# Depthwise convolution wholly on TensorE, memory attention among the input products, norm sums about a partial mean: one stage of a three-layer block on one Trainium2 core

## The chip, the cores and the metric

The kernel runs on 1 core of one Trainium2 chip. The metric is the time of the whole program on the device in microseconds (us), the median of several executions.

## What is computed

256 tokens of 1024 floats go through three layers. The first mixes forgetting attention with a state-space model and ends in a mixture of 32 experts. The second, which the change touches, is

```python
u = x @ conv_w_in                        # 2 * 768 + 256 columns
a, gate = split(u[..., :1536], 2)        # 768 channels each
h = a * sigmoid(gate)
h = depthwise_conv(h, dw_w) + dw_b       # 31 taps, causal, each channel by itself
h = layer_norm(h, ln_g, ln_b)            # over the 768 channels
y_mix = silu(h)
y_mem = memory_attention(u[..., 1536:], mem_k, mem_v)   # 4 heads of 64, 256 memory rows
x = layer_norm(ALPHA * x + concat(y_mix, y_mem) @ w_o, ...)
x = layer_norm(ALPHA * x + moe(x), ...)  # 32 experts, 1024 -> 512 -> 1024, top 2
```

The third layer has causal attention in place of the convolution, and again a mixture of 32 experts. All is float32.

## The kernel before

Five instruction streams are written out by hand, one for each engine, and wait for each other through semaphores. `finish`/`after` are milestones of an engine in a fixed order. Every PSUM bank has a list of uses fixed in advance (`plan`, `use`); `open_bank` waits until the last use was read, `close_bank` tells that it is full, `read_out`/`evacuated` that it was copied.

Weights flow through a ring of six slots of 2 MB in SBUF (`ring`), filled by SyncE's queue strictly in the order of its program. A chunk of the second layer's projections (`c3`, `c0`, `c1`, `c2`, `w2o0`, `w2o1`, line 85) keeps its slot until a named product was done (`last_use`: the query product for `c3`, `conv` 1, 3 and 5 for `c0` to `c2`, `res2` 3 for both `w2o`). Behind each in the queue stands the load of an expert matrix into that slot (`FIRST_LOADS["e2"]`, line 89). So four expert matrices can arrive during the convolution stage, and two more and an extra one after the output projection.

An expert stage (`moe`, line 874 on) has 16 steps of two experts in the second and third layer. A step needs six matrices and frees their slots part by part.

The second layer's first half, on TensorE (lines 1256 to 1320): transposes of x (`turn_to_T`), the query product `qm2`, then six products `conv_in(n)`, each with 16 matmuls of 256 columns: `a` and `gate` for 128 channels. Each float32 matmul shows as two records in the trace. ScalarE takes `sigmoid(gate)` (`conv_gate`, line 1619), VectorE multiplies by `a` (`glu_in`, line 2324) into `hpad`. Of the six channel tiles, the first two (`VEC_TILES`) are convolved on VectorE, 31 steps for each tile (lines 2341 to 2351). The other four are convolved on TensorE: ScalarE and VectorE copy every tile into four shifted stacks (`stack_taps`, eight copies of 32 partitions on each engine), and TensorE does 8 windows x 4 strips of 32 channels against weights `tap_w`, which GpSimd makes from `tap_col` during the first expert stage. Between the tap steps VectorE takes the remaining `glu_in` and `stack_taps`. After the last tap VectorE runs its part of the memory attention `at2` (`attention`, line 1735), four units of two heads by 128 tokens. TensorE's part of the attention (line 787) issues in every round the scores of one unit, four pieces of other work (`between`, here one window of the depthwise product each), the product with the values (`pv`) of an earlier unit and the transposes (`pt`) of the one after it. Then come `mean` (6 matmuls with ones), a subtraction on VectorE and a square on ScalarE, `var` (6 matmuls), the square root on ScalarE, the reciprocal and the six scalings on VectorE, and six SiLU on ScalarE.

The output projection `res2` has four outputs of 128 tokens by 512 columns, each over eight channel tiles. The two tiles of the memory attention (`k` 6 and 7) come first for all four outputs, and then the six of the convolution, which wait for `conv_out`. Then follow the residual norm, the router and the experts.

Of the kernel before, what the change touches and what calls it, by code (L numbers as in the profile page):

```python
# [28 lines left out]
P = 128  # L29
D = 1024  # L30
# [27 lines left out]
VEC_TILES = 2  # L58
# [39 lines left out]
def _build(ctx, nc, ins, out):  # L98
# [77 lines left out]
    gatez = at(0, MT, T)  # L176
    hpad = at(2048, MT, PAD + T)
    conv = at(3840, MT, T)
    sq = at(5376, MT, T)
    stat = at(6912, 4, T)  # L180
    qT2 = at(8192, 2, T)
    yT = at(9216, KD, T)
    tap_w = at(11264, MT - VEC_TILES, STACK, WINDOWS, BLOCK)
    tap_id = sb("tap_id", [P, BLOCK])
    tap_col = sb("tap_col", [P, MT - VEC_TILES, STACK, WINDOWS])
    spans = [at(5376, 9, SPAN), at(9216, 5, SPAN), at(1536, 1, SPAN), at(8704, 1, SPAN)]
    span_at = [a[:, n, :] for a in spans for n in range(a.shape[1])]

    def stacked(n, m):
        return span_at[(n - VEC_TILES) * STACK + m]  # L190

# [163 lines left out]
    for n in range(MT):  # L355
        use(("conv", n), (0, 1, 2, 3, 6, 7)[n])
    plan_attention("at2", 4)
    for n in range(VEC_TILES, MT, 2):
        use2("depthwise", n)
    use2("mean")  # L360
    use2("var")
# [124 lines left out]
    def normed(ln, e):  # L486
# [5 lines left out]
        + ["e1_sum", "x2_0", "e1_sum1", "x2_1"] + [f"glu_in{n}" for n in range(MT)] + ["conv_done", "conv_off0", "conv_off2", "conv_off4", "conv_var"]  # L492
# [162 lines left out]
    def _(po):  # L655
# [78 lines left out]
        for a in spans:  # L734
            for cols in (slice(0, PAD), slice(SPAN - STACK, SPAN)):
                step(po.memset(a[:, :, cols], 0.0))
# [4 lines left out]
    def _(pe):  # L741
# [45 lines left out]
        def attention(name, heads, qT, kT, v, causal, forget=False, between=iter(())):  # L787
# [3 lines left out]
            for n in range(heads + LAG + 1):  # L791
# [13 lines left out]
                for _ in range(4):  # L805
                    next(between, None)
# [464 lines left out]
        def depthwise():  # L1271

            after(pe, "pool", "tap_w")
            for n in range(VEC_TILES, MT):
                for name in ("stacked", "stacked_too"):
                    pe.wait_ge(flag(name), (n - VEC_TILES + 1) * STACK * STACK // 2)
                b = plan[("depthwise", n - 1)][0] if n % 2 else open_bank(pe, "depthwise", n)
                for k in range(WINDOWS):
                    for m in range(STACK):
                        last = mm(psum[m * BLOCK:(m + 1) * BLOCK, b, n % 2 * T:(n % 2 + 1) * T], tap_w[:, n - VEC_TILES, m, k, :],  # L1280
                                  stacked(n, m)[:, k * STACK:k * STACK + T], start=(k == 0), stop=(k == WINDOWS - 1))
                    if n % 2 and k == WINDOWS - 1:
                        close_bank(last, "depthwise", n - 1)
                    yield
# [5 lines left out]
        for n in range(VEC_TILES, MT, 2):  # L1290
            evacuated(pe, "depthwise", n)
        after(pe, "vec", "conv_done")
        b = open_bank(pe, "mean")
        for k in range(MT):
            last = mm(psum[:, b, 0:T], ones[:, :], conv[:, k, :], start=(k == 0), stop=(k == MT - 1))
        close_bank(last, "mean")
        b = open_bank(pe, "var")
        for k in range(MT):
            if k % 2 == 0:
                pe.wait_ge(flag("conv_sq"), k // 2 + 1)  # L1300
# [3 lines left out]
        for p in range(2):  # L1304
            evacuated(pe, "at2", "pv", p)
        w = [chunk(pe, c, D) for c in ("w2o0", "w2o1")]
        for ks in (range(MT, KD), range(MT)):
            for n in range(4):
                th, hf = n // 2, n % 2
                if ks[0] == 0 and n == 3:  # L1310
                    first_tokens("e2", x_sb)
                b = open_bank(pe, "res2", n) if ks[0] else plan[("res2", n)][0]
                for k in ks:
                    if ks[0] == 0 and n == 0:
                        pe.wait_ge(flag("conv_out"), k + 1)
                    last = mm(psum[:, b, :], yT[:, k, th * P:(th + 1) * P], w[k // 4][:, k % 4, hf * 512:(hf + 1) * 512],  # L1316
                              start=(k == MT), stop=(k == MT - 1))
                if ks[0] == 0:
                    close_bank(last, "res2", n)
# [74 lines left out]
    def _(ac):  # L1394
# [215 lines left out]
        def stack_taps(n):  # L1610

            after(ac, "vec", f"glu_in{n}")
            for m in (0, 1):
                for g in range(STACK):
                    width = min(T, SPAN - PAD + g)
                    act(stacked(n, m)[g * BLOCK:(g + 1) * BLOCK, PAD - g:PAD - g + width],
                        hpad[m * BLOCK:(m + 1) * BLOCK, n, PAD:PAD + width], ACT.Copy).then_inc(flag("stacked"), 1)

        def conv_gate(n):
            full(ac, "conv", n)  # L1620
            step(act(gatez[:, n, :], psum[:, plan[("conv", n)][0], T:2 * T], ACT.Sigmoid))
            finish(ac, "act", f"conv_gate{n}")

        for n in range(MT):
            conv_gate(n)
            if n == VEC_TILES:
                after(ac, "pool", "spans")
            if n >= VEC_TILES:
                stack_taps(n)
        attention("at2", 4, yT[:, MT:KD, :])  # L1630
        for n in range(VEC_TILES, MT, 2):
            src = full(ac, "depthwise", n)
            for x in range(2):
                last = act(conv[:, n + x, :], src[:, x * T:(x + 1) * T], ACT.Identity, bias=V("dw_b")[:, n + x:n + x + 1])
            read_out(last, "depthwise", n)
        load_rows(1)
        for n in range(0, MT, 2):
            after(ac, "vec", f"conv_off{n}")
            act(sq[:, n:n + 2, :], conv[:, n:n + 2, :], ACT.Square).then_inc(flag("conv_sq"), 1)
        after(ac, "vec", "conv_var")  # L1640
        step(act(stat[:, 1, :], stat[:, 1, :], ACT.Sqrt))
        finish(ac, "act", "conv_std")
        for n in range(MT):
            ac.wait_ge(flag("conv_norm"), n + 1)
            act(yT[:, n, :], conv[:, n, :], ACT.Silu, bias=V("ln_b")[:, n:n + 1], scale=V("ln_g")[:, n:n + 1]).then_inc(flag("conv_out"), 1)
# [47 lines left out]
    def _(ve):  # L1693
# [194 lines left out]
        def moe(e):  # L1888
# [164 lines left out]
            if e == "e1":  # L2053
                taps = V("dw_w").rearrange("p (n k) -> p n k", n=MT)
                step(ve.memset(tap_col[:, :, :, :], 0.0))
                for g in range(STACK):
                    for m in range(STACK):
                        own = taps[m * BLOCK:(m + 1) * BLOCK, VEC_TILES:MT, g:TAPS:STACK]
# [259 lines left out]
        ve.memset(hpad[:, :, 0:PAD], 0.0)  # L2318
        src = full(ve, "qm2").rearrange("p (a t) -> p a t", a=2)
        read_out(ve.tensor_copy(qT2, src), "qm2")  # L2320
        tap = flag("conv_tap")
        dw = V("dw_w")

        def glu_in(n):
            after(ve, "act", f"conv_gate{n}")
            src = full(ve, "conv", n)
            read_out(tt(hpad[:, n, PAD:PAD + T], src[:, 0:T], gatez[:, n, :], ALU.mult), "conv", n)
# [3 lines left out]
        def stack_taps(n):  # L2331

            for m in (2, 3):
                for g in range(STACK):
                    width = min(T, SPAN - PAD + g)
                    ve.tensor_copy(stacked(n, m)[g * BLOCK:(g + 1) * BLOCK, PAD - g:PAD - g + width],
                                   hpad[m * BLOCK:(m + 1) * BLOCK, n, PAD:PAD + width]).then_inc(flag("stacked_too"), 1)

        for n in range(VEC_TILES):
            glu_in(n)  # L2340
        after(ve, "pool", "spans")
        for k in range(TAPS):
            if k % 7 == 0 and k:
                glu_in(VEC_TILES + k // 7 - 1)
                stack_taps(VEC_TILES + k // 7 - 1)
            for n in range(VEC_TILES):
                w = dw[:, n * TAPS + k:n * TAPS + k + 1]
                if k:
                    ve.wait_ge(tap, VEC_TILES * (k - 1) + n + 1)
                    stt(out=conv[:, n, :], in0=hpad[:, n, k:k + T], scalar=w, in1=conv[:, n, :], op0=ALU.mult, op1=ALU.add).then_inc(tap, 1)  # L2350
                else:
                    ts(conv[:, n, :], hpad[:, n, 0:T], w, V("dw_b")[:, n:n + 1], ALU.mult, ALU.add).then_inc(tap, 1)
        attention("at2", 4, ALU.mult, lambda h, th: HD ** -0.5, False)
        ve.wait_ge(tap, VEC_TILES * TAPS)
        tell("conv_done")

        src = full(ve, "mean")
        read_out(ts(stat[:, 0, :], src[:, 0:T], 1.0 / MIX, None, ALU.mult), "mean")
        evacuated(ve, "mean")
        for n in range(0, MT, 2):  # L2360
            step(tt(conv[:, n:n + 2, :], conv[:, n:n + 2, :], rows_over(stat[:, 0, :], 2), ALU.subtract))
            tell(f"conv_off{n}")
        src = full(ve, "var")
        read_out(ts(stat[:, 1, :], src[:, 0:T], 1.0 / MIX, 1e-5, ALU.mult, ALU.add), "var")
        evacuated(ve, "var")
        tell("conv_var")
# [155 lines left out]
```

## Time and profile before

| | us |
|---|---|
| median of 3 executions | 1739.04 |
| lowest and highest | 1738.47 and 1741.09 |
| span of the profiled execution (its page gives no further time of its own) | 1737.2 |

| engine | busy, share of the span |
|---|---|
| TensorE matmul | 1603.4 us, 92% |
| TensorE weight load | 800.6 us, 46% |
| VectorE | 520.8 us, 30% |
| ScalarE | 261.6 us, 15% |
| GpSimd | 29.0 us, 2% |

The second layer begins at 484 us of the span, and its experts at about 630 us. PE stands for TensorE, PEld for its weight loads, DVE for VectorE, ACT for ScalarE, SPq for SyncE's queue of transfers. Matmuls overlap, so the difference of two start times says more than the duration of one. PEclk is the granted clock of TensorE: 1.00 is 2.4 GHz and 0.50 is 1.2 GHz. A mean share is of little use for a change in one stage; read the order of events there.

### The profile page before, as it was taken

To read this page: it belongs to the slowest core of one execution; us is meant where nothing else is said; L and a number is where in the kernel's file an instruction comes from. 1 tells how busy PE (TensorE), PEld (TensorE's weight loads), DVE (VectorE), ACT (ScalarE), POOL (GpSimd) and SP (SyncE) were. 2 spreads that over 40 slices of the span, in tenths; PEclk is the share of its full clock that TensorE was granted. 3 is DMA by queue.
4 is the path that set the end of the run, shared out by engine and by line. 5 is a ranking of instruction groups with operands and counts; after the bars stand their busy time and mean duration, and the time that the engine had idled before them with its cause. 6 is when DMAs were issued, how large, how long until landed. Compare 5 with 4: busy or idle time off the path is not lost.

```text
span 1737.2 us, 30582 instructions
## 1 busy us (share of the span) xinstructions
PE 1603.4 (92%) x12469; PEld 800.6 (46%) x12477; DVE 520.8 (30%) x1187; ACT 261.6 (15%) x516; POOL 29.0 (2%) x73
## 2 busy tenths in 40 slices
PE   7998989976788999999999999898999999999996
PEld 5486755643466453334333333674443343333332
DVE  7986333110028352111111111313541121111112
ACT  2304010000014320011010100223211010101010
POOL 4000000100000000000000000000000000000000
PEclk9998999998889999999999999998999999999999
DMA  6323559999983079999999999732489999999995
GB/s 245 146 98 145 230 204 382 422 421 421 423 328 116 25 274 415 421 423 422 422 421 422 422 422 424 323 107 88 171 317 421 422 422 422 421 422 422 422 422 235
DMA packets 79349, 570.25 MB, mean 328 GB/s; under 512 B 8865, under 2 KB 12337, under 8 KB 14385
## 3 DMA queue, kind: packets, MB, share of 16 engines
q1 hardware_dynamic: 75312, 561.14, 78.8%
q10 hardware_dynamic: 3968, 8.17, 1.4%
q8 instruction: 48, 0.79, 0.2%
q14 instruction: 21, 0.16, 0.0%
HBM read 568.22 MB, written 1.05 MB: 328 GB/s over the span
## 4 chain that ended last, share of the span: by engine, by line
PE 58%; DMA 30%; DVE 7%; issue 2%; ACT 1%; SPq 1%; ACTq 1%; DVEq 0%; PEldq 0%
DMA space<-in_e_up 20%; PE psum L1012 18%; DMA space<-in_e_down 10%; PE psum L1051 9%; PE psum L773 6%; PE psum L781 5%; PE psum L1064 4%; PE psum L929 3%; PE psum L836 2%; PE psum L1360 2%; PE psum L1316 2%; DVE space L2350 1%; PE psum L1142 1%; PE psum L825 1%; PE psum L797 1%
## 5 line engine op out<-in xcount | busy, mean ns | idle before, releaser
L1012 PE MATMUL psum<-space 128*32 (+1 forms) x5056 | 523.8, 566 | 55.2 <-DMA space<-in_e_up 44.8
L1012 PEld LDWEIGHTS psum<-space 128*32 128x32 f32 x5056 | 168.4, 113 | 395.6 <-issue 381.4
L1051 PE MATMUL psum<-space 128*32 128x512 f32 (+1 forms) x2304 | 257.2, 597 | 8.6 <-DMA space<-in_e_down 8.6
L2012 DVE TENSOR_TENSOR space<-space,psum 128x512 f32<-128x512 f32 (+1 forms) x40 | 25.4, 635 | 584.4 <-PE psum L1012 584.4
L1064 PE MATMUL psum<-space 128*128 128x512 f32 x320 | 150.3, 612 | 0.0
L773 PE MATMUL psum<-xT,space 128*128 128x256 f32 x640 | 144.9, 389 | 4.3 <-ACT xT L1670 2.1
L1051 PEld LDWEIGHTS psum<-space 128*32 128x32 f32 x2304 | 72.5, 110 | 163.8 <-issue 163.8
L773 PEld LDWEIGHTS psum<-xT,space 128*128 128x128 f32 x640 | 124.6, 196 | 23.5 <-issue 5.8
L1064 PEld LDWEIGHTS psum<-space 128*128 128x128 f32 x320 | 54.2, 189 | 96.8 <-issue 72.1
L2019 DVE COPY space<-psum 128x512 f32<-128x512 f32 x40 | 27.7, 692 | 233.9 <-PE psum L1051 233.9
L929 PE MATMUL psum<-space,xT 128*128 128x128 bf16 x1024 | 89.4, 219 | 0.0
L1478 ACT ACTIVATE space<-psum 128x512 f32<-128x512 f32 (+1 forms) x40 | 22.2, 555 | 418.5 <-PE psum L1012 418.4
L929 PEld LDWEIGHTS psum<-space,xT 128*128 128x128 bf16 x1024 | 68.0, 98 | 27.2 <-issue 26.8
L1440 ACT ACTIVATE space<-psum 128x512 f32<-128x512 f32 x43 | 25.7, 597 | 356.6 <-PE psum L929 267.7
L929 PE MATMUL psum<-space,PT_buf 128*128 128x128 bf16 x512 | 70.4, 219 | 0.0
L781 PE MATMUL psum<-space,xT 128*128 128x512 f32 (+1 forms) x160 | 62.9, 551 | 0.2 <-PE psum L1168 0.2
L1971 DVE COPY space<-psum 128x512 f32<-128x512 f32 x43 | 29.7, 691 | 109.8 <-PE psum L929 78.4
L1484 ACT ACTIVATE space<-psum 128x512 f32<-128x512 f32 x40 | 23.9, 597 | 235.1 <-PE psum L1051 235.1
L781 PEld LDWEIGHTS psum<-space,xT 128*128 128x128 f32 x160 | 30.2, 190 | 30.7 <-issue 29.4
L929 PEld LDWEIGHTS psum<-space,PT_buf 128*128 128x128 bf16 x512 | 39.4, 98 | 0.0
L916 PE MATMUL psum<-space 128*128 128x128 f32 x288 | 35.8, 278 | 0.2 <-DVE space L1950 0.2
L916 PEld LDWEIGHTS psum<-space 128*128 128x128 f32 x288 | 33.5, 192 | 4.0 <-issue 4.0
(360 smaller groups left out, 1336.2 us busy)
## 6 DMA issues: line engine op xcount, KB each, us to landing
space<-in_e_up SPq DMA_DIRECT2D x160, 1024.0 KB, 20.5
space<-in_e_down SPq DMA_DIRECT2D x160, 1024.0 KB, 20.5
space<-in_e_gate SPq DMA_DIRECT2D x156, 1024.0 KB, 21.0
space<-in_stream SPq DMA_DIRECT2D x25, 2048.0 KB, 15.9
rows<-in_rows ACTq DMA_DIRECT2D x9, 512.0 KB, 8.2
rows<-in_e_gate SPq DMA_DIRECT2D x4, 1024.0 KB, 26.4
space<-in_stream SPq DMA_DIRECT2D x2, 1024.0 KB, 8.4
x_sb<-in_x SPq DMA_DIRECT2D x2, 512.0 KB, 4.1
```

Source lines behind the costliest of these rows:

```text
L773: last = mm(psum[:, b, n * T:(n + 1) * T], w[:, k, c * P:(c + 1) * P], rhs[:, k, :], start=(k == 0), stop=(k == K - 1))
L781: last = mm(psum[:, b, 0:c1 - c0], lhs[:, k0 + k, th * P:(th + 1) * P], w[:, k, c0:c1], start=(start and k == 0), stop=(stop and k == K - 1))
L836: last = mm(psum[:, b, n * T:(n + 1) * T], w[:, k, c * P:(c + 1) * P], rhs[:, k, :], start=(k == 0), stop=(k == K - 1))
L916: last = mm(psum[:, (4, 7)[half], k * P:(k + 1) * P], tok[:, th, (4 * half + k) * P:(4 * half + k + 1) * P], S[:, par, th, :], start=(th = ...
L929: last = mm(psum[:, (4, 7)[half], k * P:(k + 1) * P], parts[n][th][:, cols], S_half[:, par, th, :], start=(n == 0 and th == 0), stop=(n == ...
L1012: last = mm(psum[r, 5 + g, 0:FW], xg[:, u, k, r], w, start=(k == 0), stop=(k == KD - 1))
L1051: last = mm(psum[r, (4, 7)[half], :], hT[:, f, r], w, start=(f == 0), stop=(f == F - 1))
L1064: last = mm(psum[:, 2 * th + half, :], SwT[:, th * P:(th + 1) * P], og[:, half * 512:(half + 1) * 512], start=False, stop=False, skip_grou ...
L1316: last = mm(psum[:, b, :], yT[:, k, th * P:(th + 1) * P], w[k // 4][:, k % 4, hf * 512:(hf + 1) * 512], start=(k == MT), stop=(k == MT - 1))
L1360: return mm(psum[:, b, :], yT[:, k, th * P:(th + 1) * P], w3o[k // 4][:, k % 4, hf * 512:(hf + 1) * 512], start=not started, stop=(k == MT ...
L1971: ve.tensor_copy(xg[:, par, 4:8, :], psum[:, 7, :].rearrange("p (k c) -> p k c", k=4)).then_inc(flag("moe_xgB"), 1)
L2019: ve.tensor_copy(og[:, 512:1024], psum[:, 7, :]).then_inc(flag("moe_outB"), 1)
```

## The change

All six tiles are convolved on TensorE, and the tap loop on VectorE is gone. The memory attention comes first on all engines, right after the query product: between its units TensorE issues the `conv_in` products, two pieces of two matmuls in each of the first four rounds and four in the last three. The rest of `conv_in` follows with the depthwise product of tile n - 2 behind the input product of tile n. The depthwise products of tiles 4 and 5 stand behind the sum of the first four tiles (`head_mean`). Their mean is subtracted from all six tiles; `mean` is then the mean of what is left, and the variance comes as the mean of squares less its square. Three of the four memory parts of `res2` are issued between these, one between `mean` and `var`. `tap_w` grows from four tiles to six, `hpad` becomes a ring of three tiles without padding, `gatez` a ring of two.

```diff
-VEC_TILES = 2
+HEAD_TILES = 4
     for n in range(MT):
-        use(("conv", n), (0, 1, 2, 3, 6, 7)[n])
+        use(("conv", n), n % 2)
     plan_attention("at2", 4)
-    for n in range(VEC_TILES, MT, 2):
-        use2("depthwise", n)
-    use2("mean")
-    use2("var")
+    for n, bank in ((0, 6), (2, 7), (4, 6), (5, 7)):
+        use(("depthwise", n), bank)
+    use(("head_mean",), 0)
+    use(("mean",), 1)
+    use(("var",), 0)
 # GpSimd: six tiles of tap_w, two memsets of all stacks
-        for tile in range(MT - VEC_TILES):
+        for tile in range(MT):
 # TensorE
-                for _ in range(4):
+                for _ in range(fill(n)):
                     next(between, None)
         def conv_in(n):
             w = chunk(pe, f"c{n // 2}", 512)
-            to_T(w, (2 * (n % 2), 2 * (n % 2) + 1), ("conv", n), xT)
-        for n in range(MT):
-            conv_in(n)
+            yield from to_T_steps(w, (2 * (n % 2), 2 * (n % 2) + 1), ("conv", n), xT, KD, 2)
+        def depthwise(n):
+            pe.wait_ge(flag("stacked"), (n + 1) * STACK * STACK // 2)
+            pe.wait_ge(flag("stacked_too"), (n + 1) * STACK * STACK // 2)
...
+            for k in range(WINDOWS):
+                for m in range(STACK):
+                    last = mm(psum[m * BLOCK:(m + 1) * BLOCK, b, half * T:(half + 1) * T], tap_w[:, n, m, k, :],
+                              stacked(n, m)[:, k * STACK:k * STACK + T], start=(k == 0), stop=(k == WINDOWS - 1))
+        def convolution():
+            for n in range(MT):
+                yield from conv_in(n)
+                if n == 2:
+                    after(pe, "pool", "tap_w")
+                if n >= 2:
+                    depthwise(n - 2)
+                    yield
         attention("at2", 4, qT2, lambda p: mem_k[:, p, :], lambda s, h: mem_v[:, s, h * HD:(h + 1) * HD], False,
-                  between=depthwise())
+                  between=convolution(), fill=lambda n: 2 if n < 4 else 4)
...
+        evacuated(pe, "depthwise", 0)
+        evacuated(pe, "depthwise", 2)
+        open_bank(pe, "head_mean")
+        close_bank(sums(("head_mean",), conv, range(HEAD_TILES)), "head_mean")
+        depthwise(4)
+        project_mem(0)
+        depthwise(5)
+        project_mem(1)
+        project_mem(2)
+        after(pe, "vec", "conv_off0")
+        after(pe, "vec", "conv_off2")
         b = open_bank(pe, "mean")
...
         close_bank(last, "mean")
+        project_mem(3)
         b = open_bank(pe, "var")
...
-        for ks in (range(MT, KD), range(MT)):
-            for n in range(4):
...
+        for n in range(4):                       # res2: only the six convolution tiles are left
+            for k in range(MT):
 # ScalarE
-        for n in range(MT):
-            conv_gate(n)
-            if n >= VEC_TILES:
-                stack_taps(n)
-        attention("at2", 4, yT[:, MT:KD, :])
+        attention("at2", 4, memT2, {4: lambda: conv_gate(0), 5: first_taps, 6: lambda: conv_gate(1)})
+        stack_taps(1)
+        for n in range(2, MT):
+            conv_gate(n)
+            stack_taps(n)
+            if n == 4:
+                take_depthwise(0)
+        take_depthwise(2)
 # VectorE
-        for k in range(TAPS):
...
-            for n in range(VEC_TILES):
...
-                    stt(out=conv[:, n, :], in0=hpad[:, n, k:k + T], scalar=w, in1=conv[:, n, :], op0=ALU.mult, op1=ALU.add).then_inc(tap, 1)
-        attention("at2", 4, ALU.mult, lambda h, th: HD ** -0.5, False)
+        attention("at2", 4, ALU.mult, lambda h, th: HD ** -0.5, False)
+        for n in range(MT):
             glu_in(n)
+            stack_taps(n)
+        m_head, m_rest, rstd, m_sq = (stat[:, n, :] for n in (0, 2, 1, 3))
+        src = full(ve, "head_mean")
+        read_out(ts(m_head, src[:, 0:T], 1.0 / (HEAD_TILES * P), None, ALU.mult), "head_mean")
+        for n in range(0, HEAD_TILES, 2):
+            step(tt(conv[:, n:n + 2, :], conv[:, n:n + 2, :], rows_over(m_head, 2), ALU.subtract))
+        for n in range(HEAD_TILES, MT):
+            read_out(stt(out=conv[:, n, :], in0=src[:, 0:T], scalar=V("dw_b")[:, n:n + 1], in1=m_head, op0=ALU.add, op1=ALU.subtract),
+                     "depthwise", n)
...
+        step(tt(m_sq, m_rest, m_rest, ALU.mult))
+        read_out(stt(out=rstd, in0=src[:, 0:T], scalar=1.0 / MIX, in1=m_sq, op0=ALU.mult, op1=ALU.subtract), "var")
         tell("conv_var")
+        for n in range(0, MT, 2):
+            last = counted(tt(conv[:, n:n + 2, :], conv[:, n:n + 2, :], rows_over(m_rest, 2), ALU.subtract))
         after(ve, "act", "conv_std")
-        step(ve.reciprocal(stat[:, 1, :], stat[:, 1, :]))
+        step(ve.reciprocal(rstd, rstd))
```

## Rows read from the trace of the kernel before

**Rows 1.** The page, part 4: shares of the chain that ended last.

```profile
PE 58%; DMA 30%; DVE 7%; issue 2%; ACT 1%; SPq 1%; ACTq 1%; DVEq 0%; PEldq 0%
```

**Rows 2.** The chain in time, 484 to 640 us: start us, us, what.

```profile
484.40 4.31 issue
...
583.62 22.32 PE psum L1316 x52
```

**Rows 3.** The chain in time, one step late in the second layer's experts.

```profile
902.26 25.50 DMA space<-in_e_up
```

**Rows 4.** Instructions in time, TensorE: start, us, engine, line, shapes, count, [idle before <-releaser].

```profile
543.99 0.70 PE L797 MATMUL psum<-mem_k,space 64*128 64x256 f32 x4
544.62 1.93 PE L1280 MATMUL psum<-space 128*32 128x256 f32 x32
546.48 0.70 PE L797 MATMUL psum<-mem_k,space 64*128 64x256 f32 x4
...
556.18 1.22 PE L797 MATMUL psum<-mem_k,space 64*128 64x256 f32 x4 [7.13 <-DVEq L1760]
557.33 2.91 PE L1280 MATMUL psum<-space 128*32 128x256 f32 x32
...
566.30 0.66 PE L814 MATMUL psum<-PT_buf,mem_v 128*64 128x128 f32 x8
...
567.47 1.93 PE L1280 MATMUL psum<-space 128*32 128x256 f32 x32
...
575.90 2.83 PE L1295 MATMUL psum<-space,ones 128*128 128x256 f32 x12 [1.01 <-issue]
580.79 2.83 PE L1301 MATMUL psum<-space,ones 128*128 128x256 f32 x12 [2.06 <-ACT space L1639]
```

**Rows 5.** The same, VectorE.

```profile
502.65 0.69 DVE L2320 COPY space<-psum 128x512 f32<-128x512 f32 x1 [10.52 <-PE psum L773]
...
523.84 0.42 DVE L2327 TENSOR_TENSOR space<-psum,space 128x256 f32<-128x256 f32 x1 [0.84 <-ACTq L505]
...
555.29 0.69 DVE L1757 TENSOR_SCALAR rows<-psum 128x512 f32<-128x512 f32 x1
...
558.74 0.60 DVE L1774 TENSOR_SCALAR rows<-rows,small 128x256 f32<-128x256 f32 x2
...
579.23 2.37 DVE L2361 TENSOR_TENSOR space<-space 128x512 f32<-128x512 f32 x3
583.66 0.42 DVE L2364 TENSOR_SCALAR space<-psum 128x256 f32<-128x256 f32 x1 [2.06 <-PE psum L1301]
584.66 1.75 DVE L2368 RECIPROCAL space<-space 128x256 f32<-128x256 f32 x1 [0.58 <-ACTq L505]
586.45 2.10 DVE L2370 TENSOR_TENSOR space<-space 128x256 f32<-128x256 f32 x6
```

**Rows 6.** The same, ScalarE.

```profile
523.37 0.38 ACT L1621 ACTIVATE space<-psum 128x256 f32<-128x256 f32 x1 [6.52 <-PE psum L773]
524.42 3.48 ACT L1616 ACTIVATE space<-space 32x254 f32<-32x254 f32 x8 [0.66 <-DVEq L505]
...
573.36 0.84 ACT L1634 ACTIVATE space<-psum,vec 128x256 f32<-128x256 f32 x2
...
586.91 3.06 ACT L1645 ACTIVATE space<-space,vec 128x256 f32<-128x256 f32 x6 [0.93 <-DVE space L2370]
```

**Rows 7.** Stretches: A:B length, busy of PE, PEld, DVE, ACT, POOL, PEclk, DMA share, GB/s.

```profile
549.00:556.00 7.00, 0.05 (x4) 0.00 (x0) 6.58 (x19) 4.59 (x9) 0.00 (x0) 0.75 0.25 105
556.00:558.00 2.00, 1.82 (x12) 0.93 (x16) 1.28 (x2) 1.08 (x4) 0.00 (x0) 0.50 0.00 0
558.00:560.00 2.00, 2.00 (x28) 0.83 (x20) 1.89 (x5) 1.11 (x5) 0.00 (x0) 0.66 0.00 0
...
630.00:634.00 4.00, 4.00 (x39) 3.58 (x42) 2.76 (x10) 0.60 (x1) 0.00 (x0) 1.00 0.51 207
...
493.00:498.00 5.00, 4.93 (x12) 3.98 (x13) 0.00 (x0) 1.00 (x1) 0.00 (x0) 0.51 1.01 426
```

More of the change, by code:

```diff
@@ L174, in _build, with mixed2 @@
     P_buf = rows[:, :, :].rearrange("p a (b t) -> p (a b) t", b=4)
[L176 to L181, printed above, removed]
+    conv = at(0, MT, T)
+    qT2 = at(1536, 2, T)
+    memT2 = at(2048, 2, T)
+    gatez = at(2560, 2, T)
+    stat = at(2560, 4, T)
+    hpad = at(3584, 3, T)
+    spans = at(4608, 4 * STACK, SPAN)
+    sq = at(4608 + 2 * STACK * SPAN, MT, T)
+    convT2 = at(9216, MT, T)
     yT = at(9216, KD, T)
-    tap_w = at(11264, MT - VEC_TILES, STACK, WINDOWS, BLOCK)
+    tap_w = at(9216, MT, STACK, WINDOWS, BLOCK)
     tap_id = sb("tap_id", [P, BLOCK])
-    tap_col = sb("tap_col", [P, MT - VEC_TILES, STACK, WINDOWS])
-    spans = [at(5376, 9, SPAN), at(9216, 5, SPAN), at(1536, 1, SPAN), at(8704, 1, SPAN)]
-    span_at = [a[:, n, :] for a in spans for n in range(a.shape[1])]
+    tap_col = sb("tap_col", [P, MT, STACK, WINDOWS])
+    eps = small[:, 14:15]
     def stacked(n, m):
-        return span_at[(n - VEC_TILES) * STACK + m]
+        return spans[:, n % 4 * STACK + m, :]
+    def mixed2(k):
+        return convT2[:, k, :] if k < MT else memT2[:, k - MT, :]
     qT3 = at(0, MT, T)
@@ L733, in _ @@
         po.wait_ge(flag("moe_sum_ready"), 1)
-        for a in spans:
-            for cols in (slice(0, PAD), slice(SPAN - STACK, SPAN)):
-                step(po.memset(a[:, :, cols], 0.0))
+        for cols in (slice(0, PAD), slice(SPAN - STACK, SPAN)):
+            step(po.memset(spans[:, :, cols], 0.0))
         finish(po, "pool", "spans")
@@ L785, in to_tok, with attention @@
             return last
-        def attention(name, heads, qT, kT, v, causal, forget=False, between=iter(())):
+        def attention(name, heads, qT, kT, v, causal, forget=False, between=iter(()), fill=lambda n: 4):
             nbuf, buf = buffers(name)
@@ L1269, in _ @@
         evacuated(pe, "memv")
[L1271 to L1284, printed above, removed]
@@ L1286, in _ @@
-        attention("at2", 4, qT2, lambda p: mem_k[:, p, :], lambda s, h: mem_v[:, s, h * HD:(h + 1) * HD], False,
-                  between=depthwise())
-        for n in range(VEC_TILES, MT, 2):
-            evacuated(pe, "depthwise", n)
-        after(pe, "vec", "conv_done")
+        attention("at2", 4, qT2, lambda p: mem_k[:, p, :], lambda s, h: mem_v[:, s, h * HD:(h + 1) * HD], False,
+                  between=convolution(), fill=lambda n: 2 if n < 4 else 4)
+        for p in range(2):
+            evacuated(pe, "at2", "pv", p)
@@ new lines, in _, with project_mem, sums @@
+        w2o = [chunk(pe, c, D) for c in ("w2o0", "w2o1")]
+        def project_mem(n):
+            th, hf = n // 2, n % 2
+            b = open_bank(pe, "res2", n)
+            for k in (6, 7):
+                mm(psum[:, b, :], mixed2(k)[:, th * P:(th + 1) * P], w2o[1][:, k % 4, hf * 512:(hf + 1) * 512],
+                   start=(k == MT), stop=False)
+        def sums(name, src, ks):
+            b = plan[name][0]
+            for k in ks:
+                last = mm(psum[:, b, 0:T], ones[:, :], src[:, k, :], start=(k == 0), stop=(k in (HEAD_TILES - 1, MT - 1)))
+            return last
@@ L1295, in _ @@
             last = mm(psum[:, b, 0:T], ones[:, :], conv[:, k, :], start=(k == 0), stop=(k == MT - 1))
         close_bank(last, "mean")
+        project_mem(3)
         b = open_bank(pe, "var")
         for k in range(MT):
-            if k % 2 == 0:
-                pe.wait_ge(flag("conv_sq"), k // 2 + 1)
+            pe.wait_ge(flag("conv_sq"), (1, 1, 2, 2, 3, 4)[k])
             last = mm(psum[:, b, 0:T], ones[:, :], sq[:, k, :], start=(k == 0), stop=(k == MT - 1))
         close_bank(last, "var")
-        for p in range(2):
-            evacuated(pe, "at2", "pv", p)
@@ L1306, in _ @@
-        w = [chunk(pe, c, D) for c in ("w2o0", "w2o1")]
-        for ks in (range(MT, KD), range(MT)):
-            for n in range(4):
[L1309 to L1319, printed above, removed]
+        for n in range(4):
+            th, hf = n // 2, n % 2
+            if n == 3:
+                first_tokens("e2", x_sb)
+            for k in range(MT):
+                if n == 0:
+                    pe.wait_ge(flag("conv_out"), k + 1)
+                last = mm(psum[:, plan[("res2", n)][0], :], mixed2(k)[:, th * P:(th + 1) * P],
+                          w2o[k // 4][:, k % 4, hf * 512:(hf + 1) * 512], start=False, stop=(k == MT - 1))
+            close_bank(last, "res2", n)
@@ L1612, in stack_taps @@
             after(ac, "vec", f"glu_in{n}")
+            if n >= 4:
+                full(ac, "depthwise", 0)
             for m in (0, 1):
@@ L2317, in _ @@
         take_T("x2T")
-        ve.memset(hpad[:, :, 0:PAD], 0.0)
+        step(ve.memset(eps, 1e-5))
         src = full(ve, "qm2").rearrange("p (a t) -> p a t", a=2)
         read_out(ve.tensor_copy(qT2, src), "qm2")
-        tap = flag("conv_tap")
-        dw = V("dw_w")
         def glu_in(n):
@@ L2331, in stack_taps @@
         def stack_taps(n):
+            if n >= 4:
+                full(ve, "depthwise", 0)
             for m in (2, 3):
@@ L2353, in _ @@
-        attention("at2", 4, ALU.mult, lambda h, th: HD ** -0.5, False)
-        ve.wait_ge(tap, VEC_TILES * TAPS)
-        tell("conv_done")
+            stack_taps(n)
+        m_head, m_rest, rstd, m_sq = (stat[:, n, :] for n in (0, 2, 1, 3))
+        src = full(ve, "head_mean")
+        read_out(ts(m_head, src[:, 0:T], 1.0 / (HEAD_TILES * P), None, ALU.mult), "head_mean")
+        evacuated(ve, "head_mean")
+        for n in range(0, HEAD_TILES, 2):
+            step(tt(conv[:, n:n + 2, :], conv[:, n:n + 2, :], rows_over(m_head, 2), ALU.subtract))
+            tell(f"conv_off{n}")
@@ L2357, in _ @@
+        for n in range(HEAD_TILES, MT):
+            src = full(ve, "depthwise", n)
+            read_out(stt(out=conv[:, n, :], in0=src[:, 0:T], scalar=V("dw_b")[:, n:n + 1], in1=m_head, op0=ALU.add, op1=ALU.subtract),
+                     "depthwise", n)
+            evacuated(ve, "depthwise", n)
+            tell(f"conv_off{n}")
         src = full(ve, "mean")
-        read_out(ts(stat[:, 0, :], src[:, 0:T], 1.0 / MIX, None, ALU.mult), "mean")
+        read_out(ts(m_rest, src[:, 0:T], 1.0 / MIX, None, ALU.mult), "mean")
```

59 lines of the change are left out of this document (30 added, 29 removed).

## The prediction

> **What bounds the kernel now.** I read the shares of the chain first: TensorE holds 58% of it, transfers 30%, VectorE only 7% [rows 1]. The change is in one stage, so the second view is the chain in time. It runs up to the output projection, whose 52 records take 22.32 us, or 0.429 us each, without a break [rows 2]. Late in the experts it runs through transfers, 25.50 us of each step [rows 3]. That late part cannot hide a delay of this stage: the six slots and the extra one are filled before the experts start, and then the stream itself waits for TensorE to free a slot. The share of the transfer engines is 0.00 at 556 to 560 us and 0.51 at 630 to 634 us, where the last of the matrices that had room come in [rows 7]. So the second layer's experts and all behind them shift with the moment at which the six convolution tiles can enter the projection.
>
> The third view is the timeline of each engine between two fixed points. The first is 502.65 us, when VectorE copies the finished query product [rows 5]; nothing ahead of it on TensorE changes. The second is the start of the convolution part of the projection. The memory part is 4 outputs x 2 tiles x 2 records = 16 records of 0.429 us = 6.9 us behind 583.5 us [rows 2], so it ends at 590.35. The distance is 87.7 us. In it TensorE was kept waiting by the taps on VectorE once for 7.13 us [rows 4], and the clock fell: the granted clock was 0.75 in the mean of that stretch and 0.50 after it, so 32 depthwise records took 2.91 us and the scores 1.22 us instead of 1.93 and 0.70 [rows 4, 7]. Together that is 7.1 + 1.5 us. 1.01 us ahead of `mean` and 2.06 us ahead of `var` are the other gaps [rows 4]. The whole that a perfect order could save is therefore about 11.7 us.
>
> **The work that the change puts there.** An input product takes 6.52 + 0.38 = 6.90 us from one sigmoid to the next [rows 6], six of them 41.4 us, as before. The attention's scores take 0.63 us each from start to next start (543.99 to 544.62), a pair of value product and transposes 1.17 us (566.30 to 567.47), so four of each 7.2 us, also as before [rows 4]. Half a depthwise tile takes 1.86 us from start to next start (544.62 to 546.48) [rows 4], a whole one 3.73. Two more tiles add 7.5 us. The new sum of four tiles has 8 records; 12 take 2.83 us [rows 4], so it adds 1.8 us. `mean`, `var` and the memory part of the projection have the same 2.65, 2.83 and 6.9 us. The old order closes with these prices: 41.4 + 7.2 + 14.9 + 2.65 + 2.83 + 6.9 + 11.7 = 87.6 us of the 87.7. TensorE's work grows by 9.3 us, and 11.7 - 9.3 = 2.4 us is the most that could be gained with no gap at all.
>
> The Trainium skill, TensorEngine Tiling (Array Packing), section Tiling Modes, says that a change of tiling mode drains TensorE. By that rule an unbroken tile is cheaper than two halves, since the new order has 6 blocks of such products for the 8 before. In the rows half a tile takes 1.86 us, and eight groups of four at the pace of an input product (6.90 us / 32) would take 1.73; if the 0.13 us between them is that drain, six whole tiles cost 21.6 us and not 22.4, and the sum below would be 0.8 us shorter. No row shows a whole tile without a break.
>
> **The gaps that are left.** (a) The attention now starts right after the query product and waits for its copy: 0.69 us and the signal, 0.8 us; before, the input products hid it. (b) Inside the attention I let every engine run through the new order. The first unit's probabilities are ready 4.05 us after VectorE takes the scores (555.29 to 559.34) [rows 5]; with scores from 503.5 to 504.2 and the second unit's scores taken in between, that is at 508.7. TensorE wants them at 510.5, after three scores and three fills of 1.73 us. Later rounds have as much room, and the `between` work needs its first stacked tile at 531, when ScalarE has it since 524. No gap there. (c) Adding up 502.65 + 0.8 + 7.2 + 41.4 + 4 x 3.73 gives 567.0 for the end of depthwise tile 3. The sum `head_mean` wants both pairs copied by ScalarE, which has the stacking of tile 5 in front: the last input product ends 3.73 us earlier at 563.2, then come sigmoid and product until 564.2 (523.37 to 524.3), eight stacking copies of 3.48 us and the copies of 0.84 us [rows 5, 6], to 568.7. TensorE waits 1.8 us. (d) From 568.8: sum 1.8, tile 4 3.73, memory part 1.72, tile 5 3.73, two memory parts 3.44, `mean` 2.65, memory part 1.72, `var` 2.83. That is 590.4. The subtractions of the first mean, the squares and the small square on VectorE lie beside these 21.6 us and are at least 1 us ahead of each use. If one were late, the price would be its 0.42 to 0.79 us a time.
>
> (e) After `var` the path is bare. Before, 3.3 us passed from its end (583.6) to the start of the first SiLU (586.91), all of it beside the memory part of the projection. Now this part has been spent. VectorE has 0.42 us for the variance, then three subtractions of together 2.37 us that stand ahead of the reciprocal in its queue (the square root of ScalarE fits beside them), 1.75 us for the reciprocal, and then scaling and SiLU, which start 0.46 us apart (586.45, 586.91) [rows 5, 6]. The subtractions take the place of a wait of 0.58 us, so SiLU starts 3.3 + 1.85 = 5.15 us after `var`, and its first output comes some 0.6 us later. That is a gap of 5.8 us; TensorE goes on at 596.2. The following tiles come every 0.51 us and are taken every 0.86 us, so they do not hold it.
>
> The difference is 596.2 - 590.35 = 5.9 us later.
>
> (f) A gap of 5.8 us touches the clock. After the gap of 7.13 us it was at half rate, 1.2 GHz, in 556 to 558 and came back in the next stretch [rows 7]; the loss was 1.5 us. After the 4.31 us of "issue" at 484.40 [rows 2] and the transposes, 493 to 498 us ran at 0.51 [rows 7], a loss of some 2.5 us; the gaps of 1 and 2 us left it at full rate. I take 2.0 us, between the two losses; the bounds are 0 and 2.8.
>
> Costs at nothing: the larger `tap_w` (GpSimd is idle through the first experts and has some 130 us), the larger tap columns on VectorE (beside the transfers that bound the first experts), the loads into the slots of `c0` to `c2`, which start up to 20 us later but end before 575, well ahead of the experts. If that cover failed, one matrix of 2 MB is 5 us. What goes from VectorE, 60 tap steps of 24 us, is on the path only by the 7.13 us.
>
> **Sum.** 5.9 + 2.0 = 7.9 us later. The profiled execution would go from 1737.2 to 1745.1; the median lies 1.84 us above that span, so 1739.04 + 7.9 = 1746.9 us.
>
> **Rivals.** A. The attention is not covered. Two pieces in each of the first rounds last 1.73 us, while a unit occupies VectorE for over 2 us (0.69 for the scaling, as much for the maximum, 0.60 for the probabilities, and the reciprocal) [rows 5]. If each of four rounds then waits 0.8 us, it is 3.2 us more and 1750 us. For it: probabilities come only 1.8 us before they are wanted. Against it: that slack is there already in the first round, and the last three rounds have double filling. B. The clock holds through the 5.8 us and a tile is as cheap as 3.45 us (sixteen groups at the input product's pace): 5.9 - 6 x 0.28 = 4.2 us, 1743.2 us. Against it: both gaps of 4.3 and 7.1 us cost the clock. C. Not slower: the stream of expert weights decides the end of the second layer, since its last steps are 25.50 us transfers [rows 3], and it takes up the delay. It would do so if its requests ran from a fixed time; place: the blocks that follow `res2` 3; price: all 7.9 us; it decides as soon as the stream has no pause before the first freed slot. Result 1739 us. Against it are the pauses in rows 7, and the requests wait in SyncE's queue behind `res2` 3 itself. D. Gain: every gap closes, 1739 - 2.4 = 1736.6, within the bound of no change.
>
> **Chances.** Forecast 64%, A 14%, B 9%, C 7%, D 2%, a gain from something I do not see 4%. A measurement can tell 0.2%, 3.5 us, from no change. Slower by more: forecast, A and half of B, 0.82. Within it: the other half of B, C and D, 0.14. Faster by more: 0.04. The range goes from 1741 (B and another 2 us saved) to 1751 (A, and the larger loss of the clock); it leaves out C, D and the gain.
>
> **What would show it.** The scores of `at2` start at about 503.5 us and the last input product ends near 563; there is no wait over 0.5 us between. `head_mean` has a wait of 1 to 2 us for ScalarE. The largest new sign is a wait of 5 to 6 us ahead of the convolution part of the projection, released by ScalarE's SiLU, with a clock of 0.50 in the stretch behind it, and three subtractions on VectorE between variance and reciprocal. The first router product moves by 7 to 9 us, and the distance from there to the end stays. I am wrong if whole tiles take under 3 us, if the input products among the attention are slower than 6.90 us, or if the distance from the router to the end changes by over 2 us.

## The result, and the profile after

The changed kernel takes 1745.91 us (median of 7 executions, 1740.27 to 1750.44), the one before 1738.47 us in the same series (7 executions, 1735.23 to 1741.09). The ratio is 1.0044, 95% interval 1.0029 to 1.0060: the change made the kernel slower by 5 to 10 us. The forecast was 1746.9 us.

The profiled execution has a span of 1744.2 us, 7.0 us over that of before. TensorE has 54% of the chain, transfers 31%, VectorE 9% (against [rows 1]).

The lines of the changed kernel that answer to [rows 4], from the timeline of TensorE. One input product with its depthwise tile goes from 531.02 to 541.71, the sum of four tiles waits 2.02 us for ScalarE, and the convolution part of the projection (L1350) waits 5.40 us for it.

```profile
502.23 0.70 PE L802 MATMUL psum<-mem_k,space 64*128 64x256 f32 x4 [0.86 <-DVE space L2367]
502.86 1.99 PE L841 MATMUL psum<-xT,space 128*128 128x256 f32 x8
504.78 0.70 PE L802 MATMUL psum<-mem_k,space 64*128 64x256 f32 x4
...
531.02 3.66 PE L1279 MATMUL psum<-space 128*32 128x256 f32 x64
534.61 7.17 PE L841 MATMUL psum<-xT,space 128*128 128x256 f32 x32
541.71 3.66 PE L1279 MATMUL psum<-space 128*32 128x256 f32 x64
...
563.10 3.66 PE L1279 MATMUL psum<-space 128*32 128x256 f32 x64
568.79 1.96 PE L1316 MATMUL psum<-space,ones 128*128 128x256 f32 x8 [2.02 <-ACT space L1666]
...
587.62 2.75 PE L1340 MATMUL psum<-space,ones 128*128 128x256 f32 x12
595.77 17.17 PE L1350 MATMUL psum<-space 128*128 128x512 f32 x36 [5.40 <-ACT space L1692]
```

The same kernel, VectorE, against [rows 5]: the copy of the query product, and the tail behind `var` (variance, reciprocal, scaling, first SiLU). The three subtractions stand between the variance and the reciprocal.

```profile
501.48 0.69 DVE L2367 COPY space<-psum 128x512 f32<-128x512 f32 x1 [8.20 <-PE psum L778]
...
590.50 0.42 DVE L2414 SCALAR_TENSOR_TENSOR space<-psum,space 128x256 f32<-128x256 f32 x1 [3.51 <-PE psum L1340]
591.07 1.90 DVE L2419 TENSOR_TENSOR space<-space 128x512 f32<-128x512 f32 x3
592.88 1.75 DVE L2421 RECIPROCAL space<-space 128x256 f32<-128x256 f32 x1
594.66 2.10 DVE L2424 TENSOR_TENSOR space<-space 128x256 f32<-128x256 f32 x6
```

The same kernel, stretches around that wait, in the columns of [rows 7]: TensorE stands still from 590.4 to 595.8 us, and its clock is 1.2 GHz in 596 to 598 us.

```profile
590.00:594.00 4.00, 0.38 (x2) 0.00 (x0) 3.36 (x5) 1.79 (x2) 0.00 (x0) 1.00 0.00 0
594.00:596.00 2.00, 0.23 (x1) 0.23 (x2) 1.97 (x5) 0.88 (x2) 0.00 (x0) 0.83 0.00 0
596.00:598.00 2.00, 2.00 (x3) 0.94 (x4) 0.76 (x3) 2.00 (x5) 0.00 (x0) 0.50 0.00 0
598.00:600.00 2.00, 2.00 (x5) 0.79 (x4) 0.00 (x0) 1.46 (x2) 0.00 (x0) 0.82 0.04 8
```

The chain of the changed kernel, in time, at the first full expert step and late in the experts (against [rows 3]).

```profile
640.59 13.87 PE psum L1017 x128
...
909.50 25.50 DMA space<-in_e_up
```

In the kernel before, the same first step begins in its chain at

```profile
633.60 13.87 PE psum L1012 x128
```

That is 6.99 us earlier, and the spans differ by 7.0 us. Nothing was given back behind the stage.

The books of the stage use one distance throughout: from VectorE's copy of the query product to the first record of the convolution part. It is 590.35 - 502.65 = 87.7 us before and 595.77 - 501.48 = 94.3 us after. To these 6.6 us comes the clock: 36 records take 17.17 us where they take 15.61 us in the kernels below in which the clock held, 1.6 us more. Against it stands a start of the stage that was 1.2 us earlier in this execution (501.48 against 502.65): the query product took 7.15 us and not 9.55. That is not shown to be the change's doing, since the kernel with one window below has the same order there and took 9.38 us. 6.6 + 1.6 - 1.2 = 7.0 us, the difference of the spans.

### The profile page after: what moved, and what is told of

It is laid out like the page before. It is cut to its first block, busy times and chain, and to the rows that moved or that the text cites. A ratio compares the mean times of both kernels' runs of the same rounds, so it can differ in the third digit from the quotient of the medians.

```text
span 1744.2 us, 30845 instructions
## 1 busy us (share of the span) xinstructions
PE 1612.9 (92%) x12612; PEld 804.2 (46%) x12613; DVE 504.6 (29%) x1147; ACT 268.3 (15%) x533; POOL 32.3 (2%) x69
## 4 chain that ended last, share of the span: by engine, by line
PE 54%; DMA 31%; DVE 9%; issue 2%; ACT 1%; SPq 1%; ACTq 1%; POOL 0%; DVEq 0%; PEldq 0%; POOLq 0%
DMA space<-in_e_up 31%; PE psum L1017 19%; PE psum L1056 7%; PE psum L841 5%; PE psum L778 4%; PE psum L1069 4%; PE psum L786 3%; PE psum L934 3%; PE psum L1393 2%; PE psum L1350 1%; DVE space L2263 1%; PE psum L1279 1%; PE psum L802 1%; PE psum L830 1%; PE psum L819 1%
## 5 line engine op out<-in xcount | busy, mean ns | idle before, releaser
L778 PE MATMUL psum<-xT,space 128*128 128x256 f32 x448 | 101.3, 388 | 4.2 <-ACT xT L1717 1.9
L1069 PEld LDWEIGHTS psum<-space 128*128 128x128 f32 x320 | 54.2, 189 | 96.5 <-issue 71.8
L778 PEld LDWEIGHTS psum<-xT,space 128*128 128x128 f32 x448 | 86.7, 195 | 17.7 <-issue 5.6
L841 PE MATMUL psum<-xT,space 128*128 128x256 f32 x256 | 59.7, 384 | 0.0
L841 PEld LDWEIGHTS psum<-xT,space 128*128 128x128 f32 x256 | 47.1, 190 | 9.9 <-issue 4.2
```

Of the source, the lines that this page charges most:

```text
L778: last = mm(psum[:, b, n * T:(n + 1) * T], w[:, k, c * P:(c + 1) * P], rhs[:, k, :], start=(k == 0), stop=(k == K - 1))
L841: last = mm(psum[:, b, n * T:(n + 1) * T], w[:, k, c * P:(c + 1) * P], rhs[:, k, :], start=(k == 0), stop=(k == K - 1))
L1069: last = mm(psum[:, 2 * th + half, :], SwT[:, th * P:(th + 1) * P], og[:, half * 512:(half + 1) * 512], start=False, stop=False, skip_grou ...
```

## The experiments

Every kernel was timed against the one before on the same chip. The distance and the wait are from its own profile, one for each kernel; the ratio and the median are from all its executions.

| kernel | distance, us | wait ahead of the convolution part, us | ratio to before, 95% interval | median, us |
|---|---|---|---|---|
| before | 87.7 | none | | 1737 to 1738.5 |
| changed | 94.3 | 5.40 | 1.0044 (1.0029 to 1.0060) | 1745.9 |
| memory parts behind `var` | 88.4 | none | 0.9999 (0.9988 to 1.0009) | 1737.2 |
| one mean over six tiles | 87.4 | none | 0.9997 (0.9985 to 1.0009) | 1737.0 |
| one window for tiles 4, 5 | 88.2 | 5.40 | 1.0009 (0.9995 to 1.0023) | 1738.5 |
| subtractions earlier | 92.9 | 4.04 | 1.0040 (1.0025 to 1.0056) | 1744.4 |
| products in the gap | 94.3 | 1.08 | 1.0037 (1.0019 to 1.0055) | 1741.9 |
| attention ahead alone | 80.0 | none | 0.9952 (0.9939 to 0.9966) | 1729.1 |
| and one memory part between | 78.3 | none | 0.9937 (0.9920 to 0.9955) | 1726.0 |
| and one more ahead of `mean` | 78.0 | 0.52 | 0.9935 (0.9909 to 0.9960) | 1724.9 |

**Memory parts behind `var`.** From the changed kernel:

```diff
-        project_mem(0)
         depthwise(5)
-        project_mem(1)
-        project_mem(2)
...
         close_bank(last, "mean")
-        project_mem(3)
...
         close_bank(last, "var")
+        for n in range(4):
+            project_mem(n)
```

> The changed kernel with one thing moved: all four memory parts of the output projection stand behind `var`, none among the depthwise tiles and the means. My theory (the loss comes from a bare tail: nothing is left to run beside variance, reciprocal and SiLU, and the clock falls in the gap): the wait of 5.4 us ahead of the convolution part goes, about 0.5 us appears ahead of `mean`, the clock stays at 1.00; from the copy of the query product to the start of the convolution part 89.1 us instead of 94.3, and with the clock 6.5 to 7 us less in all, about 1739 us, no different from the kernel before. Rival (the 9.3 us of added TensorE work are the loss, wherever the memory parts stand): 94 us between the two points and about 1746 us.

The wait is gone, and the 0.5 us expected ahead of `mean` did not appear. The tail starts at 580.7, where `var` ends, and the first output of SiLU is there at some 586.1 (it starts at 585.48 and takes 0.6 us). The memory parts cover this and end 1.3 us later:

```profile
577.98 2.75 PE L1336 MATMUL psum<-space,ones 128*128 128x256 f32 x12
580.57 7.03 PE L1309 MATMUL psum<-space 128*128 128x512 f32 x16
587.44 15.61 PE L1348 MATMUL psum<-space 128*128 128x512 f32 x36
```

The granted clock is 1.00 throughout, and 36 records take 15.61 us. The distance fell by 5.9 us with every product still there, to 88.4 where 89.1 was expected, and the loss in time is gone. The rival falls.

**One mean over six tiles.** From the changed kernel, on TensorE; ScalarE copies tiles 4 and 5 too, and VectorE has the three steps of before:

```diff
-        evacuated(pe, "depthwise", 0)
-        evacuated(pe, "depthwise", 2)
-        open_bank(pe, "head_mean")
-        close_bank(sums(("head_mean",), conv, range(HEAD_TILES)), "head_mean")
         depthwise(4)
-        project_mem(0)
         depthwise(5)
-        project_mem(1)
-        project_mem(2)
+        for n in (0, 2, 4, 5):
+            evacuated(pe, "depthwise", n)
...
+        for n in range(4):
+            project_mem(n)
```

> The changed kernel with the third part undone: all six tiles copied by ScalarE, one mean over six tiles, subtraction, squares, `var`, then all four memory parts, as in the kernel before; the convolution stays wholly on TensorE with the attention ahead. My theory: `mean` starts some 73 us behind the query product's copy; 87.2 us from there to the convolution part (before: 87.7), no gap over 1 us behind `var`, clock at 1.00: about 1738 us, equal to before and 8 us under the changed kernel. Rival (the partial mean hides two waits and so helps; the loss is in the two added tiles): over 94 us and 1746 us or more.

Measured: 87.4 us. The waits that the partial mean was put in for come back, 0.80 ahead of `mean` and 2.05 ahead of `var`, and it is 6.9 us shorter all the same:

```profile
571.80 2.83 PE L1317 MATMUL psum<-space,ones 128*128 128x256 f32 x12 [0.80 <-ACT space L1651]
576.68 2.83 PE L1323 MATMUL psum<-space,ones 128*128 128x256 f32 x12 [2.05 <-ACT space L1673]
579.34 7.03 PE L1308 MATMUL psum<-space 128*128 128x512 f32 x16
586.21 15.61 PE L1335 MATMUL psum<-space 128*128 128x512 f32 x36
```

Together with the first experiment: of these 6.9 us, 1.0 us (88.4 - 87.4) is the partial mean itself, and 5.9 us is where the memory parts stand.

**Attention ahead alone.** From the kernel before; on TensorE the input products go into the attention as in the change, and ScalarE's order follows:

```diff
-        use(("conv", n), (0, 1, 2, 3, 6, 7)[n])
+        use(("conv", n), n % 2)
...
 # VectorE
+        attention("at2", 4, ALU.mult, lambda h, th: HD ** -0.5, False)
         for n in range(VEC_TILES):
             glu_in(n)
         after(ve, "pool", "spans")
         for k in range(TAPS):
...
-        attention("at2", 4, ALU.mult, lambda h, th: HD ** -0.5, False)
```

> The kernel before with one part of the change alone: memory attention ahead among the input products on all engines (and the banks for that); two tiles stay on VectorE, the mean and the order behind it are as before. My theory (the wait of 7.1 us and the low clock came from VectorE doing the taps ahead of the attention, and go without moving the taps): `mean` starts 65 to 66 us behind the query product's copy, the convolution part 80 us behind it (before: 87.7), about 1731 us. Rival (the taps on VectorE, 24 us beside 12 us of stacking, then end last and hold `mean`): 83 us or more, 1734 us or more. Rival 2 (the input products lose time among the attention): over 85 us.

TensorE goes from the last input product through four tiles to `mean` with a wait of 1.01 us, and the taps on VectorE end beside it:

```profile
554.13 10.57 PE L1272 MATMUL psum<-space 128*32 128x256 f32 x192
565.71 2.83 PE L1301 MATMUL psum<-space,ones 128*128 128x256 f32 x12 [1.01 <-issue]
```

```profile
559.32 2.46 DVE L2355 SCALAR_TENSOR_TENSOR space<-space,vec 128x256 f32<-128x256 f32 x6
```

The last six tap steps end at 561.8, 3.9 us ahead of `mean`. The distance is 80.0 us, 7.7 us less than before, and the kernel is faster by 6 to 11 us. Both rivals fall. The step from here to one mean over six tiles (80.0 to 87.4) is the price of the two tiles on TensorE: 7.4 us, of which 2 x 3.59 us are the tiles themselves.

**One memory part between `mean` and `var`.** From the kernel above, with the memory part of the projection cut into four pieces:

```diff
         close_bank(last, "mean")
+        project_mem(0)
...
         close_bank(last, "var")
+        for n in range(1, 4):
+            project_mem(n)
```

> The same with one of the four memory parts between `mean` and `var`, where 2.1 us were idle. My theory: the three that are left (5.2 us) still cover the 3.3 us to the first SiLU, so 1.7 us less than the kernel with the attention ahead alone: 78.3 us between the two points, about 1729 us. Rival (cover behind `var` is too short with three): a new wait ahead of the convolution part and no gain over it.

78.3 us. The wait ahead of `var` is 0.33 us and there is none behind it, so three parts cover the tail. The two intervals overlap; by the time alone it is not shown to beat the one above, by the profile's distance it does by 1.7 us.

```profile
562.52 2.83 PE L1313 MATMUL psum<-space,ones 128*128 128x256 f32 x12 [1.00 <-issue]
565.18 1.88 PE L1308 MATMUL psum<-space 128*128 128x512 f32 x4
567.40 2.83 PE L1320 MATMUL psum<-space,ones 128*128 128x256 f32 x12 [0.33 <-ACT space L1651]
570.06 5.31 PE L1308 MATMUL psum<-space 128*128 128x512 f32 x12
575.21 15.61 PE L1331 MATMUL psum<-space 128*128 128x512 f32 x36
```

**And one more ahead of `mean`.** `project_mem(0)` ahead of the waits for the copies, `project_mem(1)` between, two behind `var`.

> The kernel before with the attention ahead, one memory part ahead of `mean`, one between `mean` and `var`, two behind `var`. My theory: the wait of 1.0 us ahead of `mean` goes, and 3.4 us behind `var` no longer cover the 3.9 us to the first output of SiLU, so a wait of 0.4 to 0.5 us comes back: 77.8 us between the two points against 78.3, 1725.5 us, in the time no difference from the one with three behind. Rival (two parts are as good as three): 77.3 us and no wait. Rival 2 (the cover is far too short): over 79 us.

78.0 us, and the wait that two parts leave is 0.52 us:

```profile
572.70 3.60 PE L1305 MATMUL psum<-space 128*128 128x512 f32 x8
576.82 15.72 PE L1332 MATMUL psum<-space 128*128 128x512 f32 x36 [0.52 <-ACT space L1658]
```

This is the clearest sight of the rule of this stage: the tail behind `var` needs some 3.9 us of other work. Here that is 572.87, where `var` ends, to 576.82. It gets three parts, two or none, and the wait is 0, 0.5 or (with the subtractions in the tail) 5.4 us. In the time the two last kernels are alike; either beats the one before and the changed one.

**One window for tiles 4 and 5.** From the changed kernel, which then leaves out seven eighths of the convolution of these two tiles:

```diff
-            for k in range(WINDOWS):
+            windows = range(WINDOWS if n < HEAD_TILES else 1)
+            for k in windows:
...
```

> The changed kernel with one of eight windows for the depthwise products of tiles 4 and 5, so seven eighths of the convolution are left out for 256 of the 768 channels. It measures what a tile costs on the path. My theory (TensorE is the bound of the stage up to `var`, a whole tile holds it 3.6 us): 56 of 64 records less in each of two tiles, 6.3 us less from the query product's copy to the convolution part (88.0 instead of 94.3), about 1739.5 us. Rival (VectorE's chain of means and subtractions holds `mean`, so products taken away turn into waits): a new wait ahead of `mean` and under 4 us less.

88.2 us, 6.1 us less, and no new wait up to `var`: products taken away on TensorE come out of the distance in full. A tile left whole goes as `x64` in 3.59 us, one window as below:

```profile
571.60 0.64 PE L1280 MATMUL psum<-space 128*32 128x256 f32 x8
...
590.65 18.57 PE L1351 MATMUL psum<-space 128*128 128x512 f32 x36 [5.40 <-ACT space L1693]
```

The wait of 5.40 us is untouched, and here the clock cost 18.57 - 15.61 = 3.0 us behind it.

**Subtractions earlier.** The loop of three subtractions goes from behind `tell("conv_var")` to behind the square of the mean.

> The changed kernel with the three subtractions of the remaining mean right behind the square of the mean, beside `var`, and not between variance and reciprocal. My theory: the wait of 5.4 us ahead of the convolution part shrinks by 1.3 us to 4.1 us (the square root of ScalarE then holds the reciprocal for 0.6 us), 93.0 us between the two points, 1744.5 us. Rival (the reciprocal and SiLU alone make the gap): no change of the wait. It is open whether the granted clock still falls; if it does not, another 1.7 us go.

As expected in the profile: a wait of 4.04 us and 92.9 us. The time (1744.4 us) cannot tell this from the changed kernel, since 1.4 us is under 0.1%. The clock fell all the same, 0.59 and 0.56 in the two stretches behind the wait:

```profile
594.00:596.00 2.00, 2.00 (x4) 0.84 (x3) 0.43 (x2) 1.98 (x5) 0.00 (x0) 0.59 0.00 0
596.00:598.00 2.00, 2.00 (x4) 0.85 (x3) 0.00 (x0) 1.15 (x1) 0.00 (x0) 0.56 0.03 8
```

**Products in the gap.** From the changed kernel:

```diff
         close_bank(last, "var")
+        idle_products(7, 20)
```

> The changed kernel with 20 bf16 products of zeros behind `var`, into a bank that nobody reads. My theory of the clock (it fell because TensorE stood still ahead of the convolution part): the products take 4.3 us of the 5.4 us, the convolution part starts at the same distance of 94.3 us, the granted clock stays at 1.00 behind it, and its first 36 records take 15.5 us instead of 17.2: 1.7 us less, 1744 us. Rival (the clock falls at this place for another reason, or the new products only push the others): 17.2 us again, or a start over 95 us.

The start stays at 94.3 us, and the 36 records take 15.72 us in place of 17.17:

```profile
588.16 4.48 PE L873 MATMUL psum<-no_sum 128*128 128x512 bf16 x20
593.73 15.72 PE L1351 MATMUL psum<-space 128*128 128x512 f32 x36 [1.08 <-ACT space L1693]
```

So the standstill was what cost the clock, 1.5 us of the loss in the profile: in all ten profiles the clock fell here in the three with TensorE idle for 4.0 to 5.4 us and in no other. The ratio, 1.0037 (1.0019 to 1.0055), does not separate it from the changed kernel; its ten executions lie between 1738.8 and 1749.5 us.

## Why the prediction was right

The mechanism and the size were right; the sum is compared here in the distance, where the forecast had 93.55 us (596.2 - 502.65) and the profile 94.3. That the sum came out as close as it did is in part luck. The stage and its clock lost 6.6 + 1.6 = 8.2 us against 7.9; in the sum the input products were 1.8 us too cheap, and tiles, attention, tail and clock 0.6, 0.3, 0.4 and 0.4 us too dear. The earlier start of 1.2 us, which no term of the sum stands for, then left 7.0 us in the span.

- **What bounds.** The stage shifts all behind it: 7.0 us at the first router product (611.90 and 618.90), 6.99 us at the first expert step, 7.0 us at the end. The transfer engines' share is 0.09 before and 1.01 after the change at 632 to 634 us, and 1.13 before and 0.00 after at 640 to 642 us, so the pause of the stream has moved with TensorE. From the first router product to the end it is 1125.3 us in both, and 1121.5 to 1125.5 in the eight other profiles, whose distances go from 78.0 to 94.3 us. Rival C (the stream takes up the delay) is refuted by that and by four kernels whose time followed their distance.
- **TensorE's work.** A whole tile took 3.59 us, not 3.73. For a tile without a break the prediction had worked out 3.60 us from the rows, beside the rule cited from the Trainium skill (TensorEngine Tiling (Array Packing), section Tiling Modes, that a change of mode drains TensorE); the 3.59 us agree with it, though no run shows the drain itself. But the input products cost more among the other products, and this I had left out: that they would be slower than 6.90 us was one of my signs of being wrong, and it came true. 8 records of an input product in the attention go in 1.92 us (502.86 to 504.78) and not 1.73, and a whole product behind a tile in 7.10 (534.61 to 541.71), not 6.90. In eleven pieces the six products took 43.2 us, not 41.4. Against these 1.8 us, the attention's own products took 6.9 us for 7.2 and the tiles up to tile 3 0.6 us less. That is why tile 3 ended 65.2 us behind the copy (566.69) and not 64.35.
- **The gaps.** Copy of the query product 0.75 us for 0.8; attention covered, as in (b): no wait stands in it, rival A is refuted; ahead of the sum of four tiles 2.02 for 1.8; from there to the end of `var` 21.6 us, as forecast, though the two tiles took 0.3 us less and three of the other pieces 0.1 to 0.2 us more each. The bare tail 5.40 for 5.8: the three subtractions took 1.8 us from start to the reciprocal's start and not 2.37. In the code a signal and a wait for the step before stood between them in the kernel before and do not now; that this is the reason is not shown.
- **The clock.** 1.6 us for 2.0. Rival B is refuted, since a tile took 3.59 us and not 3.45, and the clock did not hold: it fell in three profiles with a wait of 4.0 to 5.4 us, and stayed where the wait was 1.1 us or less.
- **What goes.** The wait of 7.13 us, the slow clock behind it and the gaps at `mean` and `var` went as said, though a gap of 2.02 us came in ahead of the sum of four tiles. The kernel with the attention ahead alone shows that 7.7 us of this had nothing to do with the two tiles.

In the profiles the change is then the sum of 7.7 us gained by the order of the attention, 7.4 us lost by two tiles on TensorE, 1.0 us by the partial mean, 5.9 us by the memory parts being spent too early, and 1.6 us of clock: 8.2 us. The median moved by 7.4 us.

## What to carry to other kernels

Work without dependencies on the engine that bounds (here 6.9 us of memory parts) belongs where that engine must wait for a chain of others, and the longest such chain here is the one behind the last sum, not the short waits ahead of it. Before a step is moved onto the bound engine, ask whether the wait that it removes is due to the step or to its place in the helper's queue: VectorE's taps stood in front of the attention, and changing this order alone gave 8 us where moving the taps gave none. A chain of start times between two fixed points is worth more than busy shares, and resolves tenths of a us (94.3 both in the changed kernel and with products in the gap) where the time of the whole does not resolve 3.

## What was not expected of the hardware

The query product runs behind a standstill of 3.75 to 4.6 us and the transposes of x in all kernels alike, but it took 9.55 us before, 9.38 with one window, 8.84 with the attention ahead alone, and 7.14 to 7.15 in the other profiles, where the clock was at 2.4 GHz already: in the changed kernel

```profile
493.00:498.00 5.00, 4.01 (x20) 3.37 (x19) 0.28 (x2) 1.88 (x2) 0.00 (x0) 1.00 1.01 429
```

against 0.51 in the same stretch of [rows 7]. The standstill is no longer where it cost 2.4 us than where it cost nothing (4.31 us before, 4.48 us after), and of all ten the longest (4.62, one window) and the shortest (3.75, attention ahead alone) both cost clock. So up to 2.4 us of a difference between two profiled executions of such a stage can be the clock's alone; the same holds for the 1.6, 1.8 and 3.0 us behind the wait in the tail (17.17, 17.41 and 18.57 us for 36 records). What decides it was not tried. Nor is it known what spreads the executions of one kernel over some 10 us, as in the seven of the changed kernel.
